# Regrouping narrow projection chunks, operator fetches, memory squares, token order and the last norm of a hybrid decoder layer

### Which function is being tuned?

```python
def _layer(x, pos, mem_k, mem_v, lat_past, kr_past, h0_re, h0_im, p, blocked):
    x = x + 0.5 * _swiglu(_rmsnorm(x, p["ffn1_norm"]), ...)        # 2048 -> 5632 -> 2048
    h = _rmsnorm(x, p["mix_norm"])
    z = h @ p["w_in"]
    u_ssm, c_q, c_kv, k_r, q_mem, gate_pre = jnp.split(z, IN_SPLITS, axis=-1)   # 1024, 768, 512, 64, 512, 3 x 2048
    y_ssm, h_re, h_im = _s5(u_ssm, ...)                            # state space scan
    y_ssm = gelu(y_ssm);  y_ssm = y_ssm * sigmoid(y_ssm @ w_glu + b_glu)
    q = _rmsnorm(c_q, q_norm) @ w_uq;  lat = concat(lat_past, _rmsnorm(c_kv, kv_norm))
    k_nope, v = lat @ w_uk, lat @ w_uv                             # 16 heads, with rope keys k_r
    y_mla = attend(q, k_nope, kr, v);  y_mem = _mem_attend(q_mem, mem_k, mem_v)
    merged = g_ssm * (y_ssm @ w_br_ssm) + g_mla * (y_mla @ w_br_mla) + g_mem * (y_mem @ w_br_mem)
    x = x + merged @ p["w_out"]
    return x + 0.5 * _swiglu(_rmsnorm(x, p["ffn2_norm"]), ...)
# then y = _rmsnorm(x, final_norm)
```

### What does the change do?

The window of 256 columns is fetched as 4 chunks of 4 row tiles and that of 128 columns as 2 chunks of 8, so the projections have 46 chunks in place of 56. The operators of the first two scan steps are fetched between the chunks. In the memory stage the loads are reordered and cut, ScalarE makes the squares, and a half of a phase computation on VectorE comes later. The columns of `ckvT` are drained by VectorE in pairs of tiles, and ScalarE does two of the four groups of the token order. The last chunk of the second feed-forward block finishes tile by tile; squares and sums follow each tile, the root comes before the reciprocal, and GpSimd does six of the sixteen tiles of the last norm.

```diff
@@ projections
+        z_tiles = [2 * WIN // width for _, width, _ in Z_WIN]
+        Z_AT = [sum(KD // t for t in z_tiles[:w]) for w in range(len(Z_WIN) + 1)]
...
-                for s in range(2):
-                    load_turned(s)
-                    load_rest(s)
                 c = CH_Z
-                for c_at, width, half in Z_WIN:
-                    for k in range(8):
+                for w_, (c_at, width, half) in enumerate(Z_WIN):
+                    for k in range(Z_AT[w_ + 1] - Z_AT[w_]):
                         n = c - CH_Z
+                        if n == 4:
+                            e.wait_ge(op_stored, 32 * (S_STEPS + 1))
+                        for s in range(2):
+                            if n == 4 + 5 * s:
+                                load_turned(s)
+                            if n == 6 + 5 * s:
+                                load_rest(s)
...
-                        load(e, c, rows(w, 256 * k, 2, at, width), 2, width)
+                        load(e, c, rows(w, z_tiles[w_] * P * k, z_tiles[w_], at, width), z_tiles[w_], width)
@@ memory stage, SyncE
-                load(e, CH_MEM, rows(t_in["w_mem_k"], 0, 2, 0, WIN), 2, WIN)
-                for q in range(4):
-                    e.dma_start(memT[:, 4 * q:4 * q + 4, :],
-                                t_in["memT"][512 * q:512 * q + 512].rearrange("(t p) n -> p t n", p=P)).then_inc(mem_in[q], 16)
...
+                e.dma_start(gains[:], t_in["gains"]).then_inc(gains_in, 16)
+                for q, (t, nt) in enumerate(MEM_PARTS):      # (0, 2), (2, 2), (4, 4), (8, 4), (12, 4)
+                    e.dma_start(memT[:, t:t + nt, :],
+                                t_in["memT"][P * t:P * (t + nt)].rearrange("(t p) n -> p t n", p=P)).then_inc(mem_in[q], 16)
+                    if q < 3:
+                        load(e, CH_MEM + q, rows(t_in["w_mem_k"], 256 * q, 2, 0, WIN), 2, WIN)
@@ memory stage, ScalarE
                 for c in range(8, 12):
                     round_w(e, CH_MEM + c, 2 * WIN)
+                    for p in (2 * c - 16, 2 * c - 15):
+                        if p >= 4:
+                            e.wait_ge(mem_added, p - 3)
+                        out = mem_acc if p == 0 else sqs[(p - 1) % 3][:, :, 0:256]
+                        e.activation(out, memT[:, 2 * p:2 * p + 2], ACT.Square).then_inc(mem_sq, 1)
@@ memory stage, VectorE
-                for p in range(8):
-                    to = (acc if p == 0 else sqs[0])[:, :, 0:256]
-                    tt(to, memT[:, 2 * p:2 * p + 2], memT[:, 2 * p:2 * p + 2], ALU.mult)
-                    if p:
-                        ins = e.tensor_tensor(acc[:, :, 0:256], acc[:, :, 0:256], to, ALU.add)
...
+                tt(v[V_PH], aim, v[V_DT], ALU.mult)
+                phase(0.0, v[V_PS])
+
+                for p in range(1, 8):
+                    e.wait_ge(mem_sq, p + 1)
...
+                    e.tensor_tensor(mem_acc if p < 7 else sqs[3][:, :, 0:256], mem_acc, sqs[(p - 1) % 3][:, :, 0:256],
+                                    ALU.add).then_inc(mem_added if p < 7 else mem_squared, 1)
+                split_h("ffn1", x, G_FFN1, 0, 1)
...
+                phase(0.25, v[V_PC])
@@ end of the projections, ScalarE
-                for j in range(3):
-                    round_w(e, CH_MLA + j, size_of_mla(MLA_ORDER[j][0], MLA_ORDER[j][3]))
+                token_order(2, 0)
+                token_order(2, 1)
                 root("kv", rstd_kv)
+                round_w(e, CH_MLA, size_of_mla(MLA_ORDER[0][0], MLA_ORDER[0][3]))
+                token_order(2, 2)
+                token_order(2, 3)
+                round_w(e, CH_MLA + 1, size_of_mla(MLA_ORDER[1][0], MLA_ORDER[1][3]))
+                token_order(3, 0)
+                token_order(3, 1)
+                round_w(e, CH_MLA + 2, size_of_mla(MLA_ORDER[2][0], MLA_ORDER[2][3]))
...
+                token_order(3, 2)
+                token_order(3, 3).then_inc(u_ordered, 1)
@@ end of the projections, VectorE
-                for a in range(2):
-                    token_order(a)
-                add_squares("kv", 0, 2)
-                token_order(2)
+                token_order(0, 0, 2)
                 mean_inv("kv", KV_LORA, bank=6)
+                token_order(0, 2, 4)
...
+                token_order(1, 0, 2)
+                drain_pairs(qmT, PD_MLA, CH_MLA)
@@ last norm, TensorE
-                sums("fin", 0)
+                e.wait_ge(fin_folded, 3)
+                parts = [square_at("fin", 0)[:, 0], last_sq(2), last_sq(3)]
+                for n_, a in enumerate(parts):
+                    if n_:
+                        e.wait_ge(last_squares, 2 + n_)
+                    ins = e.matmul(banks[:, 0, 0:N], ones[:], a, start=n_ == 0, stop=n_ == 2)
+                ins.then_inc(sq_summed, 1)
@@ last norm, ScalarE
-                root("fin", rstd)
+                for m in range(4):
+                    e.wait_ge(x_last, m + 1)
+                    e.activation(last_sq(m), x[:, 12 + m], ACT.Square).then_inc(last_squares, 1)
+                e.wait_ge(sq_summed, NORM["fin"] + 1)
+                e.activation(rstd[:], banks[:, 0, 0:N], ACT.Sqrt, scale=1.0 / D, bias=eps[:, 0:1]).then_inc(fin_root, 1)
+                e.wait_ge(fin_rstd, 1)
+                e.activation(fin_rs, rstd[:], ACT.Copy).then_inc(fin_copied, 1)
@@ last norm, GpSimd
+                for p in range(3):
+                    e.tensor_tensor(y[:, p], y[:, p], over(rstd, 2), ALU.mult).then_inc(y_pool, 1)
@@ last norm, VectorE
-                add_squares("fin", 6, 8)
-                mean_inv("fin", D)
-                e.wait_ge(rstd_ready, NORM["fin"] + 1)
-                apply("fin", x, rstd, G_FIN, 8, out=y)
+                e.reciprocal(rstd[:], rstd[:]).then_inc(fin_rstd, 1)
+                e.wait_ge(fin_rstd, 1)
+                for p in range(3, 8):
+                    for q in range(2):
+                        t = 2 * p + q
...
+                        ins = e.scalar_tensor_tensor(out=y[:, p, q], in0=x[:, t], scalar=gains[:, G_FIN + t:G_FIN + t + 1],
+                                                     in1=rstd[:] if t == 6 else fin_rs, op0=ALU.mult, op1=ALU.mult)
+                    ins.then_inc(hf_ready, 1)
```

More of the change, by code:

```diff
@@ L310, in build @@
         s5p_in = sem("s5p_in")
-        mem_in = [sem(f"mem_in{q}") for q in range(4)]
+        mem_in = [sem(f"mem_in{q}") for q in range(5)]
         memkv_in = sem("memkv_in")
         past_in = sem("past_in")
+        kr_in = sem("kr_in")
         pair_done = sem("pair_done")
@@ L346, in build @@
         y_out = sem("y_out")
+        x_last = sem("x_last")
+        last_squares = sem("last_squares")
+        fin_folded = sem("fin_folded")
+        fin_root = sem("fin_root")
+        fin_rstd = sem("fin_rstd")
+        fin_copied = sem("fin_copied")
+        y_gained = sem("y_gained")
+        y_pool = sem("y_pool")
         kr_turned = sem("kr_turned")
@@ L592, in build @@
                  (COL_KV, 512, 0), (COL_QM, 512, 0)]
-        z_cols = [width for _, width, _ in Z_WIN[2:] for _ in range(8)]
+        z_tiles = [2 * WIN // width for _, width, _ in Z_WIN]
+        Z_AT = [sum(KD // t for t in z_tiles[:w]) for w in range(len(Z_WIN) + 1)]
+        assert Z_AT[-1] == Z_CHUNKS
+        z_cols = [WIN] * (Z_CHUNKS - Z_AT[2])
         z_out = [cqT[:, 4:6], krraw[:], cqT[:, 0:4], ckvT[:], qmT[:]]
@@ L602, in z_chunk @@
             n = 0
-            while n < 40 and sum(z_cols[:n]) < cols:
+            while n < len(z_cols) and sum(z_cols[:n]) < cols:
                 n += 1
@@ L608, in build @@
         S5_C = S5_B[1:]
+        MEM_PARTS = [(0, 2), (2, 2), (4, 4), (8, 4), (12, 4)]
+        MEM_FIRST = [t // 2 for t, _ in MEM_PARTS]
         MLA_ORDER = ([("uq", un, k, n) for un in range(2) for k, n in ((0, 2), (2, 2), (4, 1), (5, 1))]
@@ L658, in visit @@
                                     "p s a i h -> p (s a) i h")).then_inc(s5_in, 16)
+                        if name == "ffn1" and step == "tail" and k == 0:
+                            e.wait_ge(half_free[0], 1)
+                            e.wait_ge(half_free[1], 1)
+                            e.dma_start(t_out["mkT"].rearrange("(h p) n -> p h n", p=P), mkT[:, :, 0:256]).then_inc(mkv_out, 16)
+                            e.dma_start(t_out["mv"].rearrange("(t p) n -> p t n", p=P), mv[:, 0:2, :]).then_inc(mkv_out, 16)
                         if c == CH_FFN1 + 15:
@@ L752, in _ @@
                 out = t_out["yT"].rearrange("(t p) n -> p t n", p=P)
-                for p in range(8):
-                    e.wait_ge(hf_ready, HR["fin"] + p + 1)
+                for p in (3, 4, 0, 5, 1, 6, 2, 7):
+                    if p < 3:
+                        e.wait_ge(y_pool, p + 1)
+                    else:
+                        e.wait_ge(hf_ready, HR["fin"] + p - 2)
                     e.dma_start(out[:, 2 * p:2 * p + 2, :], y[:, p]).then_inc(y_out, 16)
@@ L902, in gelu @@
                                  ACT.Gelu_apprx_tanh).then_inc(gelu_ready, 1)
```

(108 more changed lines are left out.)

115 lines of the change are left out of this document (63 added, 52 removed).

### Where does the old version spend its time?

One profiled execution on the slowest core, in us unless ns is written; L12 is line 12 of the kernel. 1 busy time (PEld: TensorE's weight loads), 2 busy tenths in 40 slices (PEclk: granted clock), 3 DMA queues, 4 the chain that ended last, 5 costly groups with the idle time before them and its releaser, 6 DMA issues.

```text
span 3108.2 us, 52169 instructions
## 1 busy us (share of the span) xinstructions
PE 3046.3 (98%) x20534; PEld 3013.5 (97%) x20534; DVE 1125.3 (36%) x2022; ACT 1089.4 (35%) x1400; POOL 2128.6 (68%) x1385
## 2 busy tenths in 40 slices
PE   7999999999999999999999999999999999999997
PEld 6999999999999999899999999999999999999997
DVE  7645344344422567755702121115122222122214
ACT  5433334333333433333433333334333333333332
POOL 9876666666666767654776666766766666666664
PEclk9999999999999999999999999999999999999998
DMA  6555555555555554333355455554554555555543
GB/s 209 175 155 167 168 154 170 169 171 172 168 168 159 173 206 134 98 93 96 112 159 150 145 154 150 150 149 142 157 149 149 149 149 148 150 150 150 150 149 108
DMA packets 243459, 471.90 MB, mean 152 GB/s; under 512 B 14800, under 2 KB 35856, under 8 KB 241296
## 3 DMA queue, kind: packets, MB, share of 16 engines
q1 hardware_dynamic: 241040, 455.81, 48.5%
q10 hardware_dynamic: 2304, 14.47, 1.3%
HBM read 451.28 MB, written 18.94 MB: 151 GB/s over the span
## 4 chain that ended last, share of the span: by engine, by line
PE 91%; DVE 5%; POOL 2%; DMA 1%; issue 1%; ACT 1%; SPq 0%; DVEq 0%; ACTq 0%; POOLq 0%
PE banks L464 27%; PE banks L462 27%; PE banks L463 27%; POOL wlo L422 2%; PE banks L486 1%; PE banks L488 1%; PE banks L487 1%; PE banks L1273 1%; PE banks L1298 1%; DMA raw<-i_w_in 1%; DVE elh L1490 1%; DVE hlo L1469 0%; PE banks L500 0%; PE banks L501 0%; PE banks L502 0%
## 5 line engine op out<-in xcount | busy, mean ns | idle before, releaser
L422 POOL TENSOR_TENSOR wlo<-raw,whi 128x1024 fp32r<-128x1024 f32 (+6 forms) x1352 | 2100.6, 1573 | 942.8 <-ACT whi L414 941.8
L414 ACT ACTIVATE whi<-raw 128x1024 fp32r<-128x1024 f32 (+4 forms) x848 | 868.1, 1027 | 1830.2 <-PE banks L464 1447.0
L462 PE MATMUL banks<-hhi,whi 128*128 128x320 f32 (+1 forms) x4008 | 1188.2, 310 | 19.7 <-DVE hlo L1469 11.1
L463 PE MATMUL banks<-hlo,whi 128*128 128x320 f32 (+1 forms) x4008 | 1184.4, 309 | 0.0
L462 PEld LDWEIGHTS banks<-hhi,whi 128*128 128x128 f32 x4008 | 755.3, 188 | 21.8 <-issue 12.8
L463 PEld LDWEIGHTS banks<-hlo,whi 128*128 128x128 f32 x4008 | 755.2, 188 | 0.5 <-issue 0.2
L464 PE MATMUL banks<-hhi,wlo 128*128 128x320 f32 (+1 forms) x4008 | 682.5, 309 | 5.6 <-POOL wlo L422 5.6
L464 PEld LDWEIGHTS banks<-hhi,wlo 128*128 128x128 f32 x4008 | 610.7, 188 | 8.1 <-POOL wlo L422 7.9
L462 PE MATMUL banks<-phi,whi 128*128 128x320 f32 x1408 | 416.5, 309 | 2.0 <-DVE silu_g L1703 2.0
L463 PE MATMUL banks<-plo,whi 128*128 128x320 f32 x1408 | 416.4, 309 | 0.0
L1680 DVE SCALAR_TENSOR_TENSOR x<-banks,x 128x320 f32<-128x320 f32 x416 | 175.2, 484 | 521.8 <-PE banks L464 521.8
(11 more groups left out here) (290 smaller groups left out, 2645.2 us busy)
## 6 DMA issues: line engine op xcount, KB each, us to landing
raw<-i_ffn_w_gate SPq DMA_DIRECT2D x176, 512.0 KB, 3.7
raw<-i_ffn_w_up SPq DMA_DIRECT2D x176, 512.0 KB, 3.7
raw<-i_ffn_w_down SPq DMA_DIRECT2D x176, 512.0 KB, 3.9
raw<-i_w_in SPq DMA_DIRECT2D x136, 512.0 KB, 3.7
raw<-i_w_post SPq DMA_DIRECT2D x80, 512.0 KB, 4.0
s_operators<-op ACTq DMA_DIRECT2D x8, 1254.0 KB, 5.6
op<-s_operators SPq DMA_DIRECT2D x8, 1254.0 KB, 6.0
raw<-i_w_uq SPq DMA_DIRECT2D x16, 384.0 KB, 3.2
```

Of the source, the lines that this page charges most:

```text
L414: e.activation(whi[:, c % SPL, 0:size], raw[:, slot, 0:size], ACT.Copy).then_inc(w_hi, 1)
L422: ins = e.tensor_tensor(wlo[:, c % SPL, s], raw[:, c % RAW, s], whi[:, c % SPL, s].bitcast(F32), ALU.subtract)
L462: e.matmul(out, wh[:, q, s], ahi[:, k + q, 0:cols], start=first and q == 0, stop=False)
L463: return e.matmul(out, wh[:, q, s], alo[:, k + q, 0:cols], start=False, stop=False)
```

### What were the times without the change?

| | |
|---|---|
| time, median of 3 runs | 3107.88 us (3106.55 to 3111.03) |
| the profiled execution | 3110.03 us, span 3108.2 us |
| TensorE busy | 3046.3 us, 98% |
| weight loads of TensorE | 3013.5 us, 97% |
| GpSimd busy | 2128.6 us, 68% |
| VectorE busy | 1125.3 us, 36% |
| ScalarE busy | 1089.4 us, 35% |
| HBM traffic | 151 GB/s over the span |

### What did the forecast say?

TensorE, busy for 98% of the span, was taken to set the time. Savings of 6.5 + 1.5 + 3 + 2.3 + 7.5 + 5 + 6.4 = 32 us, of which 31 were forecast, gave 3077 us, range 3066 to 3090.

### What happened to the run time?

Change in run time: -0.96%.

The changed kernel takes 3079.32 us (median of 4 runs, 3076.57 to 3081.45) against 3107.3 us before in the same runs: a ratio of 0.9904, interval 0.9892 to 0.9917. The profiled execution of the changed kernel took 3081.23 us, its span 3079.4 us, 28.8 us less than the span before.

The account below looks back on a forecast made before the run.

Parts of the forecast that it names:

- End of the projections: Projections' end: 9.15 us idle behind VectorE's token order, squares and drains; halving token order and draining by pairs saves 7.5 us.
- Start of the projections: Projections' start: a 13.10 us weight load stands behind operator fetches; moving these between chunks saves 3 of 4.1 idle us.
- Narrow chunks: Narrow columns of the projections cost 2.6 us; full chunks with the same number of matmuls should save 2.3 us.
- Memory stage: Memory stage: TensorE idles 8.9 us, VectorE late; eight squares on ScalarE and one delayed phase remove some 6.5 us.
- Earlier start: Start of the memory stage: smaller first loads should start it about 1.5 us sooner.
- The clock: Three wide stretches below TensorE's full clock, worth 1.8 + 1.7 + 3.4 = 6.9 us; 5 us counted, since idle time ahead goes.
- The end: Kernel's end: norms by tiles bring the first output pair from about 3099.0 to 3092.9; output transfers then bind; 6.4 us counted.

### Why the total came out as predicted, and which of its terms did not

The main cause of the gain is that TensorE no longer waits in the projections: that stretch went from 223.6 to 203.2 us, 20.4 of the 28.8 us between the two profiled executions. Its idle time there fell from 16.4 to 1.4 us, and its busy time, for the same 1440 matmuls, from 207.2 to 201.8 us. With the parts put back together (operator fetches and memory stores ahead of the weight loads, narrow chunks, token order on VectorE) the stretch took 223.9 us and the kernel 0.9958 of the time before, against 0.9904 with the whole change. The forecast was 3077 us, the time 3079.3.

The projections and the memory stage (length, TensorE's busy us and matmuls, then the other engines, PEclk, DMA share, GB/s), first the two before the change, then the two after:

```profile
1024.96:1248.56 223.60, 207.19 (x1440) 202.76 (x1438) 143.63 (x267) 80.22 (x138) 162.86 (x243) 0.98 0.48 155
9.66:69.48 59.82, 50.65 (x300) 44.13 (x300) 50.74 (x60) 31.76 (x49) 59.82 (x70) 1.00 0.66 208
1020.31:1223.51 203.20, 201.80 (x1440) 200.16 (x1438) 129.76 (x254) 81.27 (x133) 146.09 (x192) 1.00 0.54 184
10.25:63.34 53.09, 49.75 (x301) 45.13 (x301) 32.09 (x43) 34.59 (x56) 51.29 (x68) 1.00 0.70 234
```

| term of the sum | forecast, us | measured, us |
|---|---|---|
| idle time of the memory stage | -6.5 | -5.8 |
| earlier start of TensorE | -1.5 | +0.6 |
| idle time in the projections (3 + 2.3 + 7.5) | -12.8 | -15.0 |
| the clock, measured as TensorE's busy time in the projections | -5 | -5.4 |
| end | -6.4 | -4.5 |
| everything else | 0 | +1.4 |

That the total came within 3 us is in part luck: the earlier start and the end fell short by 2.1 and 1.9 us and the rest of the kernel grew by 1.4, while the projections gave 2.6 us more than was counted.

- **End of the projections, 7.5 us and the clock behind it: held.** VectorE's list was what TensorE waited for. Of the 9.15 us idle before, 0.96 are left. With the token order on VectorE again the stretch grew by 7.9 us: a wait of 6.8 us for the adds of the latent squares, and a granted clock of 0.87 in the 26 us around it. The work moved to ScalarE did not come back as a wait for rounded weights.
- **Start of the projections, 3 us: right effect, incomplete cause.** The step said that a weight load of 13.10 us stood behind the operator fetches. With the fetches alone put back the load took 11.35 us, but TensorE idled only 1.34 us and the projections grew by 1.9 us. Only with the stores of the memory keys and values ahead of the fetches as well were there 3.47 us idle and a clock of 0.96. The first weight load was issued 15.6 us ahead of the stage there (1005.77 against 1021.37) and 17.3 us ahead with the fetches alone (1003.43 against 1020.72): that these 1.7 us of lead are what decides was read from the two traces and not tried. The prediction overlooked the stores.
- **Narrow chunks, 2.3 us: mis-sized.** With the narrow columns alone cut into small chunks again the projections took 3.4 us more. Beside the late weights there was a wait of 1.5 us for the rotary keys' drain on ScalarE (1.7 us in the kernel before), which the sum had left out.
- **Memory stage, 6.5 us: held in size, by way of another engine.** The stage went from 59.82 to 53.09 us; with the squares back on VectorE it took 58.07. The step put the cost on VectorE's own list, which reached the memory keys late. With the squares back TensorE waited 5.4 us for GpSimd's splits of the weights in place of 0.4: the splits had a median of 1.18 us beside them and 0.74 us when ScalarE makes the squares and VectorE only adds into PSUM. The Trainium skill, page "SBUF — State Buffer", section "Who interferes with whom", says that a VectorE instruction with two inputs in SBUF contends with a GpSimd instruction that reads SBUF, and one with at most one such input outside the two-port modes does not; the trace agrees, 1.18 against 0.74 us. The wait for the memory keys at the stage's end stayed (2.9 us, 3.4 before): it now ends with ScalarE's root (61.72 us), which stands behind the first rounding of the feed-forward block and so behind a weight load that landed at 58.21 us, and not with VectorE's squares.
- **Earlier start, 1.5 us: failed.** Smaller first loads were to start TensorE sooner; it started 0.6 us later. VectorE still waited for the scan's parameters at the head of its list, and their load had been moved back in the queue:

```profile
8.79 1.35 DVE L1549 SCALAR_TENSOR_TENSOR hlo<-memT,gains,hhi 128x256 fp32r<-128x256 f32 x2 [7.69 <-DMA s5p<-i_s5p]
```

  The step failed a second time: with that wait taken away TensorE started at 7.48 us, and the feed-forward block still at 63.59 (63.34 with the wait). In this one run an earlier start of TensorE was worth nothing: GpSimd, with 40 splits in a row from 7.38 us on, and the weight loads paced the stage.
- **The clock, 5 us: right where the waits went, not everywhere.** The start and the end of the projections, 0.95 and 0.93 before, are at 1.00. But of the three stretches from which the clock was counted, the one of the memory stage (1.8 us) had it behind its end: the stage itself ran at 1.00, and only the first 5.5 us of the feed-forward block below it, before (first row) and after the change:

```profile
69.48:75.00 5.52, 5.52 (x27) 5.52 (x28) 5.52 (x7) 2.40 (x4) 5.52 (x7) 0.69 0.56 183
63.34:69.00 5.66, 5.66 (x28) 5.66 (x29) 5.66 (x7) 2.73 (x6) 5.66 (x7) 0.70 0.45 153
```

  And the profiled execution has a stretch below the full clock inside the first feed-forward block, which before was at 1.00:

```profile
238.00:258.00 20.00, 18.09 (x113) 17.83 (x112) 8.78 (x26) 9.49 (x18) 10.46 (x5) 0.91 0.29 91
```

  By estimate that is 20 x 0.09 = 1.8 us, about the 1.5 us that this block grew. TensorE waits 1.9 to 2.0 us there in both kernels. Of the eight kernels' profiled executions four have this stretch at 0.91 and four, the one before among them, at 1.00; what decides was not settled.
- **The end, 6.4 us: mis-sized by 1.9.** The first output pair came 7.0 us after the last matmul (3062.63 to 3069.66) in place of 12.2 (3086.93 to 3099.09): 5.1 us sooner, where 6.1 were worked out and 6.4 put into the sum. The last tile's add on VectorE began 0.9 us after the last matmul, behind adds of squares in its list, where the adds began at once before; the forecast had not counted that. From there the output took 9.7 us (3069.66 to 3079.4) and not the 9.1 us of before (3099.09 to 3108.2): the transfers bind, as the prediction said, and the faster products did not help.

### What carries over to other kernels?

Where one engine is 98% busy, add up its gaps stretch by stretch with the clock behind each, and for each gap ask which engine's list holds the releasing operation; moving work between lists paid here where the operation stood behind unrelated work (the latent squares behind the token order). Before crediting one operation in a queue with a late load, count everything that stands ahead of it: the fetches alone left TensorE idle for 1.34 us, and with two stores of half a megabyte each ahead of them it was 3.47. And an earlier start of the busiest engine was worth nothing in a stage that another engine paced, so look at the chain of that stage first.

### What did the runs show of the hardware that was not expected?

One scaling of the memory softmax on VectorE, 128 x 256 elements, took 5.46 us in the profiled execution of the changed kernel, where the next of the same size took 0.34 us. It lay beside 12 splits of GpSimd in a row:

```profile
1229.98 5.88 POOL L442 TENSOR_TENSOR wlo<-raw,whi 128x96 fp32r<-128x96 f32 x12
1230.34 0.18 DVE L1921 RECIPROCAL stats<-stats 128x3 f32<-128x3 f32 x1 [3.28 <-ACT mem_p L982]
1230.55 6.09 DVE L1925 TENSOR_SCALAR mem_p<-mem_p,stats 128x256 f32<-128x256 f32 x3
1236.67 1.20 DVE L1914 TENSOR_REDUCE stats<-banks 128x1 f32<-128x256 f32 x3
```

The three scalings together took 6.09 us here, 0.99 us before the change, where GpSimd was idle for most of that time, and 2.06 us with the fetches put back, beside a run of 12 splits as well. TensorE waited 3.5 us for it. The memory attention took 57.5 us in this execution and 53.4 with the fetches put back, 52.8 with the narrow chunks put back, so against the 56.7 us of before those two show a gain that this execution does not. The four times of the changed kernel lie at 3076.6, 3077.4, 3081.2 and 3081.5 us, and the profiled one is among the upper two; that this collision separates them was argued from the traces and not tried.

The Trainium skill, page "SBUF — State Buffer", section "Who interferes with whom", says that a `tensor_scalar` on VectorE can enter a two-port mode, and that in such a mode whichever of VectorE and GpSimd issues first has the ports they share for its whole instruction while the other blocks. No run here shows the mode of this scaling; it took nearly as long as the whole run of 12 splits, of about half a microsecond each (5.88 / 12), and not as one.
